# Hybrid decoder layer: channel sums of the 31-tap convolution on VectorE, and the scan's gate product one block later

### What is the reference?

```python
z = rms_norm(h, pre_norm_w) @ w_in + b_in          # 2048 -> 5 x 1024 columns
x_lru, g_lru, u_conf, g_conf = split(z)            # 1024, 1024, 2048, 1024
xc = causal_depthwise_conv(x_lru, w4, b4)          # width 4
y_lru = rg_lru(xc, w_a, b_a, w_x, b_x, lam) * silu(g_lru)
v = u_conf[..., :1024] * sigmoid(u_conf[..., 1024:])
v = causal_depthwise_conv(v, w31, b31)             # width 31
v = silu(layer_norm(v, ln_w, ln_b))                # mean and variance over 1024 channels
y_conf = (v @ pw_w + pw_b) * silu(g_conf)
y = concatenate([y_lru, y_conf]) @ w_out
h = h + rms_norm(y, post_norm_w)
```

### What does the change do?

ScalarE now writes only the squares, as float32, into a buffer of two groups (`csq`). VectorE adds each group of C and its squares into float32 sums (`sums`), both groups of a block at one place in its order. TensorE adds up over channels once, with four float32 matmuls, behind the Conformer gate projection m = 3; before, group 15 was added behind m = 1. The product of scan and gate of block j moves from late in block j + 1 into block j + 2, ahead of the own gate inputs of block j + 1; that of block 6 stands behind the last sums. The first load of output weights moves from block 2 behind the statistics, as the sums take its place in memory.

```diff
-        CCB = [place("ccb%d" % i, (2, 512), BF16) for i in range(2)]
+        CSQ = [place("csq%d" % i, (4, 128), F32) for i in range(2)]
...
+        SUMS = place("sums", (4, 2, 128), F32)
+        ONES32 = RSTD
...
-            def stats(g4):
-
-                e.wait_ge(S.a_c2, g4 + 1)
+            def stats():
+
+                e.wait_ge(S.v_sum, 32)
+                e.wait_ge(S.v_o32, 1)
                 for i in range(4):
-                    ins = e.matmul(PSB[6][:, 0:256].rearrange("p (a b) -> p a b", a=2), lhsT=onesblk,
-                                   rhs=CCB[g4 % 2][:, :, 128 * i:128 * i + 128],
-                                   start=(g4 == 0 and i == 0), stop=(g4 == 15 and i == 3))
+                    ins = e.matmul(PSB[6][:, 0:256], lhsT=ONES32, rhs=SUMS[:, i, :, :].rearrange("p a b -> p (a b)"),
+                                   start=(i == 0), stop=(i == 3))
                 ins.then_inc(S.t_sq, 1)
...
                 gate_g(j, 0)
-                if j > 0:
-                    stats(2 * j - 1)
                 conv31(2 * j)
...
                 gates(False, j, 2)
-                stats(2 * j)
                 conv31(2 * j + 1)
...
                 elif m == 1:
-                    stats(15)
                     gates(True, 7, 0)
                 elif m == 2:
                     gates(True, 7, 1)
+                elif m == 3:
+                    stats()
...
-            def casts(g4):
+            def csq(g4):
+
                 e.wait_ge(S.v_c, g4 + 1)
                 if g4 >= 2:
-                    e.wait_ge(S.t_sq, g4 - 1)
-                src = C[:, 4 * g4:4 * g4 + 4, :]
-                e.activation(out=CCB[g4 % 2][:, 0, :].rearrange("p (a b) -> p a b", a=4), in_=src, func=AF.Copy)
-                e.activation(out=CCB[g4 % 2][:, 1, :].rearrange("p (a b) -> p a b", a=4), in_=src,
-                             func=AF.Square).then_inc(S.a_c2, 1)
+                    e.wait_ge(S.v_sum, 2 * (g4 - 2) + 2)
+                e.activation(out=CSQ[g4 % 2], in_=C[:, 4 * g4:4 * g4 + 4, :], func=AF.Square).then_inc(S.a_c2, 1)
...
+            def sums(g4):
+
+                if g4 == 0:
...
+                else:
+                    e.wait_ge(S.v_c, g4 + 1)
+                    e.wait_ge(S.v_sum, 2 * g4)
+                    e.tensor_tensor(out=SUMS[:, :, 0, :], in0=SUMS[:, :, 0, :], in1=C[:, 4 * g4:4 * g4 + 4, :],
+                                    op=ALU.add).then_inc(S.v_sum, 1)
+                    e.wait_ge(S.a_c2, g4 + 1)
+                    e.tensor_tensor(out=SUMS[:, :, 1, :], in0=SUMS[:, :, 1, :], in1=CSQ[g4 % 2],
+                                    op=ALU.add).then_inc(S.v_sum, 1)
...
                 evac_xp(j, 1)
+                if j > 1:
+                    y_lru(j - 2)
                 if j > 0:
                     gate_in(True, j - 1, 0)
                 evac_xp(j, 2)
                 if j > 0:
                     gate_in(True, j - 1, 1)
+                    sums(2 * j - 1)
                 evac_c(2 * j)
+                sums(2 * j)
                 if j > 0:
                     inject(False, j - 1)
...
                 evac_xo(j, 1)
-                if j > 0:
-                    y_lru(j - 1)
                 gate_in(False, j, 1)
...
             evac_xc(True, 7, 1)
-            e.wait_ge(S.t_sq, 16)
+            sums(15)
+            y_lru(6)
+            e.wait_ge(S.t_sq, 1)
...
-                if j == 2:
-                    load_wout(0)
...
-            e.wait_ge(S.t_sq, 16)
+            e.wait_ge(S.t_sq, 1)
+            load_wout(0)
             load_wout(1)
```

More of the change, by code:

```diff
@@ L29 @@
 SEMS = (
-    "d_wine0 d_wine1 d_wine2 d_wine3 v_on t_t1 t_t2 v_t1 v_t2 v_one d_vd2 v_xo d_dg4 d_wout0 d_wout1 d_wout2 d_wout3 d_dg0 d_dg1 t_np v_np v_row d_x0 d_x1 d_x2 d_x3 d_vecs d_flag d_npre d_wga d_wgx "
+    "v_sum v_o32 d_wine0 d_wine1 d_wine2 d_wine3 v_on t_t1 t_t2 v_t1 v_t2 v_one d_vd2 v_xo d_dg4 d_wout0 d_wout1 d_wout2 d_wout3 d_dg0 d_dg1 t_np v_np v_row d_x0 d_x1 d_x2 d_x3 d_vecs d_flag d_npre d_wga d_wgx "
     "d_win0 d_win1 d_win2 d_win3 d_win4 d_win5 d_pw d_npost d_xe0 d_xe1 d_out0 d_out1 "
@@ L216, in build_program @@
         wx0 = at[0]
-        at[0] += 4096
+        SUMS = place("sums", (4, 2, 128), F32)
+        ONES32 = RSTD
         hnt0 = at[0]
@@ L784, in _ @@
                 if j > 0:
-                    casts(2 * j - 1)
+                    csq(2 * j - 1)
                     decay(False, j - 1)
@@ L791, in _ @@
                     decay(True, j - 1)
-                casts(2 * j)
+                csq(2 * j)
                 if j > 0:
@@ L809, in silu_gc @@
                              bias=vcol("b_in", 32 + j)).then_inc(S.a_gc, 1)
-            casts(15)
+            csq(15)
             gate_r(True, 7, 0)
@@ L868, in _ @@
                                    op1=ALU.mult).then_inc(S.v_set, 1)
+            e.scalar_tensor_tensor(out=ONES32, in0=iota_g, scalar=0.5, in1=iota_h, op0=ALU.is_lt,
+                                   op1=ALU.mult).then_inc(S.v_o32, 1)
             e.memset(vcol("eps"), EPS).then_inc(S.v_set, 1)
@@ L1065, in y_lru @@
                 e.tensor_tensor(out=y, in0=IO.rearrange("p (n q) -> p q n", q=NQ), in1=y, op=ALU.mult).then_inc(S.v_yl, 1)
+            def sums(g4):
+                if g4 == 0:
+                    e.wait_ge(S.v_c, 1)
+                    e.tensor_copy(out=SUMS[:, :, 0, :], in_=C[:, 0:4, :]).then_inc(S.v_sum, 1)
+                    e.wait_ge(S.a_c2, 1)
+                    e.tensor_copy(out=SUMS[:, :, 1, :], in_=CSQ[0]).then_inc(S.v_sum, 1)
+                else:
[6 more added lines that the diff above has]
+                                    op=ALU.add).then_inc(S.v_sum, 1)
             def evac_c(g4):
```

### What did one profiled run look like?

How to read it: one execution, slowest core, us unless ns; L and a number is a source line. 1 busy time by engine, 2 the same in 40 slices (tenths; PEclk the granted TensorE clock), 3 DMA queues, 4 the chain that set the end, 5 groups by cost and what they waited for, 6 DMA issues and landing times.

```text
span 618.4 us, 11051 instructions; the slowest of 8 cores (612.3 to 618.4 us)
## 1 busy us (share of the span) xinstructions
PE 585.1 (95%) x3928; PEld 322.5 (52%) x3928; DVE 318.5 (51%) x467; ACT 302.5 (49%) x466; POOL 85.4 (14%) x129
## 2 busy tenths in 40 slices
PE   4687999999999999999999999999999999999995
PEld 1676855555555555555555555554554444444442
DVE  4355555551124484848474747579526614434443
ACT  2338575641225748475757575637994004122211
POOL 1102001001011131322222222252110000000000
PEclk9999999999999999999999999999999999999998
DMA  7999999934998444544444444169999302433352
GB/s 179 232 227 240 228 227 252 238 72 83 174 180 161 73 82 77 99 90 78 77 78 77 77 77 77 36 94 176 166 172 190 158 1 100 173 136 137 138 182 89
DMA packets 30406, 83.56 MB, mean 135 GB/s; under 512 B 11249, under 2 KB 11377, under 8 KB 26993
## 3 DMA queue, kind: packets, MB, share of 16 engines
q0 software_dynamic: 11952, 43.52, 41.0%
q1 hardware_dynamic: 18402, 39.34, 20.1%
HBM read 115.82 MB, written 10.55 MB: 204 GB/s over the span
## 4 chain that ended last, share of the span: by engine, by line
PE 73%; DVE 8%; DMA 7%; ACT 7%; issue 4%; DVEq 0%; SPq 0%; ACTq 0%
PE ps L338 39%; PE ps L613 18%; DMA xs<-xo 7%; PE ps L604 4%; PE ps L493 3%; DVE ip L1043 3%; PE ps L466 3%; PE ps L329 2%; ACT L765 1%; DVE ip L1038 1%; DVE xmp L1023 1%; ACT xmp L765 1%; ACT rp L760 1%; PE ps L502 1%; PE ps L480 1%
## 5 line engine op out<-in xcount | busy, mean ns | idle before, releaser
L338 PE MATMUL ps<-hnt,win 128*128 128x512 bf16 (+2 forms) x1488 | 265.9, 335 | 9.9 <-ACT hnt L652 6.1
L338 PEld LDWEIGHTS ps<-hnt,win 128*128 128x128 bf16 x1488 | 129.0, 100 | 122.1 <-issue 11.6
L848 ACT ACTIVATE jk<-ps 128x512 bf16<-128x512 f32 x32 | 19.1, 596 | 109.0 <-PE ps L613 108.7
L338 PE MATMUL ps<-hntp,win 128*128 128x346 bf16 (+2 forms) x576 | 66.0, 266 | 0.6 <-issue 0.5
L613 PE MATMUL ps<-wout,yc 128*128 128x512 bf16 x256 | 60.0, 379 | 0.0
L613 PE MATMUL ps<-wout,yl 128*128 128x512 bf16 x256 | 60.0, 379 | 0.0
L338 PEld LDWEIGHTS ps<-hntp,win 128*128 128x128 bf16 x576 | 42.8, 97 | 20.9 <-issue 0.9
L1218 POOL DMA_DIRECT2D win<-w_in_r x36 | 19.2, 533 | 191.4 <-PE ps L338 113.5
L643 ACT ACTIVATE jk<-xs 128x2048 bf16<-128x2048 f32 (+1 forms) x17 | 32.4, 1906 | 25.9 <-DMA xs<-xo 21.3
L1186 DVE TENSOR_TENSOR outt<-ps,npost 128x512 f32<-128x512 f32 x32 | 22.0, 689 | 44.8 <-ACT jk L848 44.7
L890 DVE SCALAR_TENSOR_TENSOR hnb<-xs,vecs,npre 128x2048 bf16<-128x2048 f32 (+1 forms) x17 | 40.0, 2350 | 1.8
(11 more groups left out here) (125 smaller groups left out, 694.5 us busy)
## 6 DMA issues: line engine op xcount, KB each, us to landing
win<-w_in_r POOLq DMA_DIRECT2D x36, 512.0 KB, 7.8
dg<-taps POOLq DMA_DIRECT2D x16, 640.0 KB, 7.7
xs<-xo SPq DMA_DIRECT2D x8, 1024.0 KB, 12.7
xs<-xp SPq DMA_DIRECT2D x8, 1024.0 KB, 15.6
wout<-w_out POOLq DMA_DIRECT2D x16, 512.0 KB, 15.3
xe<-xo SPq DMA_DIRECT2D x8, 1024.0 KB, 5.8
out<-outt SPq DMA_DIRECT2D x32, 256.0 KB, 2.2
vd<-v SPq DMA_DIRECT2D x8, 264.0 KB, 10.1
```

Of the source, the lines that this page charges most:

```text
L338: ins = e.matmul(out, lhsT=WIN[win_slot(q)][:, k, :], rhs=rhs(k), start=(k == 0), stop=(k == KT - 1))
L848: e.activation(out=JK2, in_=PSB[(i % 2) * 4 + dsl], func=AF.Square, accum_out=OSQ[i][:, dsl:dsl + 1]).then_inc(S.a_osq, 1)
```

### How long did it take before?

| what | value |
|---|---|
| time, median of 3 runs | 620.35 us (619.06 to 621.82) |
| the profiled execution's own time | 619.98 us |
| its span on the slowest core, and the cores | 618.4 us; 612.3 to 618.4 us |
| TensorE (PE) busy | 585.1 us, 95% of the span |
| VectorE (DVE) busy | 318.5 us, 51% |
| ScalarE (ACT) busy | 302.5 us, 49% |
| GpSimd (POOL) busy | 85.4 us, 14% |
| product of scan and gate (L1065), 8 times | 16.0 us, mean 1999 ns |
| evacuation of the 31-tap convolution (L1073), 16 times | 11.0 us, mean 688 ns |
| casts for the statistics (L777 and L778), 16 times each | 10.1 us and 9.8 us |
| statistics matmuls (L502), 64 times | 9.6 us, mean 273 ns |

### What did the forecast say?

TensorE was taken to set the block loop's pace, with a chain from the late statistics to the seventh projection behind it. Loop −11.3 us (6.5 and 4.8), behind it +7.4: 620.35 us becomes 616.4, range 612.3 to 621.0.

### Did it help?

Faster: a run takes 0.7% less time than it did.

The changed kernel takes 616.32 us (615.15 to 616.91, 5 runs) against 620.35 us before: a ratio of 0.993 with a 95% interval of 0.9911 to 0.9948, so about 0.7% less. The forecast was 616.4 us. The medians in this document leave out executions in which the cores of one die show a lower granted clock, such as one of 675.9 us of the kernel with the product moved alone.

A forecast was written before the change was run, and what follows sets the result against it.

The forecast's parts named there:

- Statistics matmuls leave the loop: Block loop, TensorE: 15 of 16 groups of four statistics matmuls go, 0.43 us each, so 6.5 us less.
- VectorE's new adds fall into its waits: Block loop, VectorE: two more adds per group, about 0.69 us each, fall mostly into its 3 to 4 us waits.
- Both of TensorE's waits close: Block loop: TensorE's waits behind VectorE's xmp and ScalarE's ro should nearly close, 4.8 us less.
- The reason: Block loop: moving the 2.0 us gate product frees VectorE to evacuate the convolution; ScalarE's exponentials start about 1.9 us sooner.
- Behind the loop: After the loop: later float32 statistics start VectorE's mean about 9 us later, the seventh projection about 7.4 us later.
- 1.7 us for the float32 matmuls: Behind the loop, TensorE: four float32 statistics matmuls of 256 columns should take about 1.7 us.
- The stages behind it keep their pace: After the seventh gate projection: the later stages were to keep their pace.
- The strongest way to the other side: Loop waits stay as new sums hold up inject: only 6.5 us off, late statistics cost 9.5 us, 623.4 us.

### Why the prediction came out so close

**The main cause of the outcome** is a difference of two large effects, and each was forecast too small. The block loop gets 14.4 us shorter (239.3 to 224.9 us): 6.5 us are statistics matmuls that leave it, the other 7.9 us are stops of TensorE that close. The stretch behind the loop gets 9.3 to 10.5 us longer, as the channel statistics come two gate projections later. With the statistics put back behind the second gate projection the kernel took 608.23 us in place of 616.32 us: their late place costs about 8 us of the time. The forecast of 616.4 us was −11.3 and +7.4; measured were −14.4 and about +10. That the two errors cancel is luck: the total proves less than it seems.

**Statistics matmuls leave the loop: 6.5 us.** Right. Two groups leave each block, and the traces show their 0.43 us each missing.

**VectorE's new adds fall into its waits.** Right but for one block. VectorE is busy 21.8 us more, and ahead of the product that feeds the scan (`inject`) it still waits 1.85 us where it waited 3.94. One stop of 0.44 us stays ahead of TensorE's P gate (the gate product of the tokens ahead) in the third block, which takes 28.99 us in place of the 28.36 of the others; the kernel with the sums on VectorE and the product in its old place has it too, and its cause is open. The adds take 0.69 us (median); the Trainium skill's "VectorE: DVE Perf Modes", section on the TRN2 errata, gives 691 ns for a float32 add of 512 elements per lane, and this case's trace agrees.

**Both of TensorE's waits close: 4.8 us.** They closed but for that one, and the term is the first that was mis-sized: the loop lost 14.4 − 6.5 = 7.9 us of waiting. The sum took the idle time that the waits' rows give, 0.33 us a block ahead of the P gate and 0.42 ahead of the second product of an own gate (the gate product of the core's own tokens). Measured from one start to the next, the same stops cost 0.50 and 0.60 us, and a third stop, of 0.19 us ahead of the first own gate, is in none of those rows. That is 1.29 us a block in place of 0.75. The third stop hangs on GpSimd's cast of the own convolution: before the change the gate starts 0.26 us behind the end of the cast, after it 1.37 us.

**The reason was half right.** The forecast gave both waits to VectorE, free earlier once the product of scan and gate moves. With that product moved alone (614.92 us, loop 234.4 us) the stops at the own gates went and those at the P gate stayed, 2.3 us as before; this one move brings as much time as the whole change. With all changed but the product's place (620.57 us, loop 229.2 to 229.4 us) the P gate's stops went, but for the one named, and a stop at the own gates stayed, 2.8 us in six blocks, behind GpSimd's cast. The P gate hangs on a chain from TensorE's convolution through ScalarE's casts to VectorE's scan, and what shortened it is one cast less, not VectorE's earlier start.

**Behind the loop: +7.4 us.** The path was right: the later mean delays the centring, the normalisation, ScalarE's SiLUs and the seventh gate projection. The mean starts 18.4 us behind the loop's end in place of 9.35, VectorE's centring and no longer ScalarE's rstd sets the start of the normalisation, and TensorE stops 6.55 us ahead of the seventh gate projection where it stopped 0.27. Float32 matmuls take 1.73 us in place of 0.43. The longer stop and the slower matmuls, 6.28 + 1.30 us, make 7.6 us. The forecast's own working doesn't reach its numbers: 9 us less the 0.87 us of wait for rstd is 8.1, not 7.4. The traces give the rest: the centring takes 6.74 us in place of 8.22, as a second wait in it, 0.44 us for ScalarE's input gate, is gone as well. Nor does its 1.7 us for the float32 matmuls follow from the 1.07 us that it names for one of 512 columns: half of that, four times, is 2.1 us.

**What was left out is the clock.** From within the stop on, the granted clock is 0.50, the level of 1.2 GHz, for 6.8 us on six cores and 10.2 us on two, and the seventh projection took 5.93 us in place of 3.45 on the core read, so that 6.28 + 1.30 + 2.48 = 10.06 us is all that the stretch grew by. With 58 matmuls in the stop whose result nobody reads the projection started as late, the clock stayed full on all eight cores, and the kernel took 613.75 us in place of 616.32. That run shows it as a cost of its own. By the Trainium skill's "TensorE: Matmul & The Clock Gate", "What's actually happening", activity is what releases the gate, and an idle TensorE goes back to 1.2 GHz; the traces agree.

**"The stages behind it keep their pace."** Right: −0.25 us, 0 and 0.

**The strongest way to the other side** (the waits stay because the sums hold up inject, 623.4 us) did not happen. VectorE still waits for the square root ahead of inject, 1.85 us in place of 3.94, and inject starts 4.11 us behind the evacuation of the convolution in place of 4.63: the two adds and the cast that is gone took up half of the slack and no more. The kernel did come to 620.57 us with the product left in its old place, but there too VectorE waited 1.85 us ahead of inject.

The two parts of the change overlap a little: they would make a loop of 239.3 − 10.0 − 4.9 = 224.4 us, and it takes 224.9 us. Most of that is the product's move, worth 0.79 us a block with both casts on ScalarE (30.54 to 29.75 us) and 0.71 us with one (29.07, the median, to 28.36 us). Not settled are the cause of the stop left in the third block and what moving the first load of output weights does alone.

### What carries over to other kernels?

- A change that takes work out of a loop may place the rest where it delays a serial chain behind the loop. Price the two apart, and follow the chain to the first instruction that TensorE has to wait for: here moving one line back was worth 8.1 us, twice the 4.0 us of the whole change.
- Take the price of a stop from the distance between the starts on both sides, less the same distance where there is no stop; the idle time in the row is less, 0.75 against 1.29 us a block here.
- When a change makes TensorE stand still for several microseconds, add the work behind the stop at half clock: here, for a stop of 6.55 us, 1.7 to 2.9 us by core.

### What did the runs show of the hardware?

- Eight float32 records of 256 columns each stand in the trace for the four statistics matmuls, and together they take 1.73 us from the first start to the next instruction, against 0.43 us for four of bfloat16 and the same columns: four times as long.
- The fall of the clock comes late. On core 1 of the changed kernel TensorE stood still from 414.3 us; the granted clock was full until 416.4 us and half from then to 426.6 us, although TensorE was busy again from 420.9 us on (columns as in the stretches above):

```profile
412.00:416.40 4.40, 2.34 (x11) 0.88 (x9) 4.40 (x5) 0.82 (x1) 0.53 (x1) 1.00 1.06 171
416.40:421.00 4.60, 0.11 (x1) 0.14 (x2) 4.60 (x5) 4.59 (x12) 0.00 (x0) 0.50 1.06 167
421.00:426.60 5.60, 5.60 (x14) 1.96 (x13) 5.60 (x6) 5.60 (x16) 0.00 (x0) 0.50 1.00 165
426.60:431.00 4.40, 4.40 (x27) 2.21 (x26) 1.99 (x3) 4.40 (x13) 0.00 (x0) 1.00 0.98 167
```

- The same 6.55 us of stop therefore cost different cores different times: the stretch behind the loop took 36.9 us on core 4 and 38.1 us on core 5.
